# Decode attention over a paged cache: keys stored transposed by the host side, no key transposes in the kernel, four sequences scored in one step

## The chip, the cores and the metric

The kernel runs on one core of one Trainium2 chip. The metric is the device time of one launch in microseconds (us), the median of three runs. All arithmetic is 32-bit floating point.

## What is computed

One step of a one-layer decoder with two kinds of tokens: 512 prompt tokens and 32 sample tokens (8 sequences with 4 new tokens each). The sample tokens attend to a past of 1024 positions, which lies in pages of 128 rows, found through a page table. The reference, cut to the sample part that matters here:

```python
def mla_attend(q_lat, q_rope, q_pos, kv_row, k_pos):
    ckv, krope = kv_row[..., :128], kv_row[..., 128:]          # latent (key and value), rotary key (32)
    s = einsum('bthc,bkc->bhtk', q_lat, ckv) + einsum('bthr,bkr->bhtk', q_rope, krope)
    p = masked_softmax(s * MLA_SCALE, k_pos <= q_pos)
    return einsum('bhtk,bkc->bthc', p, ckv)
...
    mla_all = concatenate([cache_mla[page_table].reshape(B, 1024, 160), P['mla_row']], axis=1)
    o_lat = mla_attend(P['q_lat'], P['q_rope'], pos, mla_all, k_pos)
    ...  # the same form twice more: "sel" (selected blocks of cache_sel_kv, 1024 positions) and
         # "win" (state_win_kv, the last 512 positions), keys and values 2 groups x 64 wide
```

The rest is projections of all tokens, a compression of a third cache, causal attention of the prompt tokens (four branches), an output projection and a layer norm.

## The kernel before

The order of the work is written out once, by `plan()`, as a list of steps; every engine walks the same list and does its part of each step. TensorE therefore works strictly in the order of the list: where it waits at a step, everything behind that step waits too. Two lists are merged by `weave(a, b)`, which always takes the next step of the list whose share of weight done is smaller.

- First part (to about 286 us): products of all tokens with `w_in` (steps `proj`, in six column blocks), woven with the compression of the cache (`chunks`, `hid`, `cmpout`). `hid` of the last tile, number `PT`, is the last reader of the chunk buffers.
- Second part (about 286 to 527 us): the list `s`, the attention of the sample tokens, woven with the list `p`, the prompt attention of three branches, 72 units numbered 0 to 71 (steps `pscore`, `pturn`, `pvalue`; total weight 85.2).
- Third part (527 us to the end): the fourth prompt branch and the output projection.

The sample attention has six items: mla 0, mla 1, sel 0, win 0, sel 1, win 1. The number is a group of four sequences; 4 tokens x 8 heads x 4 sequences fill the 128 rows of a tile. An item reads the pages of its four sequences from SBUF. For each sequence b:

- `keys` (`turn_keys`, L934 to L955): the rows of the pages are turned by TensorE, eight 128x128 transposes for 1024 positions (four for win), and for mla eight more for the 32 rotary columns. ScalarE and VectorE copy the results from PSUM to `kt` and `krp` (`keys_out`).
- `score` (L957 to L974): per bank of 512 positions a product of 32 query columns with `kt` (L968 for mla, L971 for sel and win), and for mla one with `krp` (L969) that adds the rotary part. The result lands in 32 of the 128 partitions of the bank.

When all four are scored come `new` (the four new tokens), `min`, `exp`, `norm` (softmax, VectorE and ScalarE), and then, after the first scores of the next item, `probs` (transposes of the probabilities) and `pv` (`weigh`, L1021: products with the values, for each page four products in a row that write 32 partitions each). The steps `keys`, `score`, `probs` and `pv` are spread among the prompt units by their weights. The profile's lines are those of the statement that emits an instruction; all transposes are L803. A product of 32-bit numbers appears as two MATMUL instructions, a transpose as one.

All loads are issued by SyncE (SP), in its own fixed order. A page is one DMA: SP loads the page number into a register (`page`, L643), works out the address and issues the DMA (L667). 64 pages of `cache_mla` (80 KB each) go to the buffer `ring`, those of `cache_sel_kv` (128 KB each) and the windows to 2048-column slots of `ring` (0 to 4) and `wring` (5, 6) when these are free. SP's order: page loads for mla sequence 0; results out; a wait for the gates (L726, `gate_done`), 56 mla pages; 17 stores of rows; sel pages of two sequences; wait for `pv` of mla 0; sel pages of two; wait for `pv` of mla 1; windows and the next pages; and so on.

Of the kernel before, what the change touches and what calls it, by code (L numbers as in the profile page):

```python
# [15 lines left out]
P = 128  # L16
# [10 lines left out]
ST = PT  # L27
# [132 lines left out]
KEYS_T = {"mla": 4, "sel": 2, "win": 1}  # L160
# [10 lines left out]
def turn_parts(kind, *a):  # L171

    if kind == "keys":
        return (KEYS_T[a[0]] + 1) // 2
    return (PAGES_OF[a[0]] // 4 + 2) // 2 if kind == "probs" else 0


def plan():
# [33 lines left out]

    cmp += [([("keys", *ITEMS[0], b, part)], 1) for b in range(2) for part in range(2)]
# [3 lines left out]
    s = [([("qhead",)], 1), ([("wuk", 0)], 1), ([("wuk", 1)], 1), ([("qlat",)], 1.5), ([("zrecip", *seq[-1])], .5)]  # L217
# [4 lines left out]
    for n, x in enumerate(ITEMS):  # L222
        last = ITEMS[n - 1] if n else None
        nxt = ITEMS[n + 1] if n + 1 < len(ITEMS) else None
        body = [([("score", *x, 0)], 1)]
        if last:
            body.append(([("probs", *last)], 1))
        body.append(([("score", *x, 1)], 1))
        if last:
            body.append(([("pv", *last)], 2))  # L230
        body += [([("keys", *x, 2)], 1.5), ([("keys", *x, 3)], 1.5), ([("score", *x, 2)], 1), ([("new", *x)], .5),
                 ([("score", *x, 3)], 1), ([("min", *x)], 1.5)]
        body += [([("keys", *nxt, 0)] if nxt else [], 1.5), ([("exp", *x)], 1.5),
                 ([("keys", *nxt, 1)] if nxt else [], 1.5), ([("norm", *x)], 1.5)]
        if last and last[0] == "sel":

            g = last[1]
            body.insert(8, ([("kup", 2 * g)], .6))
            body.insert(10, ([("kup", 2 * g + 1)], .6))
        if last and last[0] != "sel":  # L240
            body.insert(6, ([("oturn", "sel" if last[0] == "win" else "mla", last[1])], 1))
        c = {("mla", 1): (0, 0), ("win", 0): (4, 1)}.get(x)
        if c:

            a, g = c
            mixed = body[:a]
            for j, step in enumerate(body[a:]):
                mixed.append(step)
                if j < 7:
                    mixed.append(compressed(g)[j])  # L250
            body = mixed
        if x == ("sel", 0):
            body.insert(9, ([("omla",)], 1))
        s += body
# [53 lines left out]
def a_uses(kind, *a):  # L308
    if kind == "score":
        return BANKS_OF[a[0]] if a[2] == 0 else 0  # L310
    if kind == "out":
        return int(a != (0, 1))
    return {"proj": 1, "qup": 2}.get(kind, 0)


def t_uses(kind, *a):
    if kind == "post":
        return 2 if a[0] == B_Q else 1
    if kind == "keys":
        return min(2, KEYS_T[a[0]] - 2 * a[3])  # L320
# [19 lines left out]
def build(nc, io):  # L340
# [16 lines left out]
    LOADS = [(("sel", 0, 2), 5, None), (("sel", 0, 3), 6, None), (("sel", 0, 0), 4, ("mla", 0)),  # L357
             (("sel", 0, 1), 3, ("mla", 0)), (("win", 0, 0), 2, ("mla", 1)), (("win", 0, 1), 1, ("mla", 1)),
             (("sel", 1, 0), 0, ("mla", 1)), (("sel", 1, 1), 4, ("sel", 0)), (("sel", 1, 2), 3, ("sel", 0)),
             (("sel", 1, 3), 6, ("sel", 0)), (("win", 1, 0), 2, ("win", 0)), (("win", 1, 1), 1, ("win", 0))]  # L360
    SLOT_OF = {what: k for what, k, _ in LOADS}

    def ring_landed(what):

        n = 0
        for w, k, _ in LOADS:
            if k == SLOT_OF[what]:
                n += 16 * (PAGES if w[0] == "sel" else 2)
                if w == what:
                    return n  # L370

    with ExitStack() as ctx:
# [93 lines left out]
        qnbd, qrbd = take(SR), take(SR)  # L466
        qlatT = take(SR)
        qrope = take(SR)
        krp = mid[0:ROPE, 2048:4096].rearrange("p (s n) -> p s n", s=2)
# [8 lines left out]
        kt = take(2048).rearrange("p (s n) -> p s n", s=2)  # L478
# [41 lines left out]
        lnr, warm = take(2), take(1)  # L520

# [16 lines left out]
        m_land = [sem(f"m_land{i}") for i in range(DEC_B)]  # L538
        r_land = [sem(f"r_land{i}") for i in range(7)]
# [70 lines left out]
        def slot(what):  # L610
            k = SLOT_OF[what]
            return ring[:, k * SLOT:(k + 1) * SLOT] if k < SLOTS else wring[:, (k - 3) * SLOT:(k - 2) * SLOT]

        def mla_pages(bb):

            w = PAGES * ROW
            at = SLOTS * SLOT - (bb + 1) * w
            return ring[:, at:at + w].rearrange("p (k n) -> p k n", k=PAGES)
# [10 lines left out]
        def _(sp):  # L629
# [12 lines left out]
            def page(b, k):  # L642
                return sp.value_load(ptab[0:1, b * PAGES + k:b * PAGES + k + 1], min_val=0,  # L643
                                     max_val=io["cache_mla"].shape[1] - 1)
# [19 lines left out]
            def load_pages(dst, landed, b, cache):  # L664
                for k in range(PAGES):
                    n = page(b, k)
                    sp.dma_start(dst[:, k, :], cache[bass.ds(n, 1)].rearrange("a t f -> (a t) f")).then_inc(landed, 16)  # L667
# [44 lines left out]
            load_pages(mla_pages(0), m_land[0], 0, io["cache_mla"][0])  # L712
# [19 lines left out]
            for b in range(1, DEC_B):  # L732
                if b == GB:
                    wait_full(sp, K, K.at("chunks", PT, 1, 1, j=1))
                load_pages(mla_pages(b), m_land[b], b, io["cache_mla"][0])
# [15 lines left out]
            for what, k, last in LOADS:  # L751
                if last is None:
                    wait_full(sp, A, A.at("proj", B_ZNSA, NT - 1))
                elif last[0] == "sel":
                    sp.wait_ge(sel_read, last[1] + 1)
                else:
                    wait_full(sp, O, O.at("pv", *(("sel", last[1]) if last[0] == "win" else last)))
                kind, g, b = what
                if kind == "sel":
                    load_pages(slot(what).rearrange("p (k n) -> p k n", k=PAGES), r_land[k], g * GB + b,  # L760
                               io["cache_sel_kv"][0].rearrange("n t k g d -> n t (k g d)"))
                else:
                    dst = slot(what).rearrange("p (b k n) -> p b k n", b=2, n=KVW)
                    for c in range(2):
                        src = io["state_win_kv"][0, g * GB + 2 * b + c].rearrange("(k p) z g d -> p k (z g d)", p=P)
                        sp.dma_start(dst[:, c], src).then_inc(r_land[k], 16)

            wait_full(sp, A, A.at("score", *ITEMS[-1], 0))
# [26 lines left out]
        def _(pe):  # L795
# [130 lines left out]
            def source(kind, g, b):  # L926

                if kind == "mla":
                    return mla_pages(g * GB + b)
                if kind == "sel":  # L930
                    return slot((kind, g, b)).rearrange("p (k n) -> p k n", k=PAGES)
                return slot((kind, g, b // 2)).rearrange("p (b k n) -> p b k n", b=2, k=4)[:, b % 2]

            def turn_keys(kind, g, b, part):  # L934

                if part == 0 and kind == "mla":
                    pe.wait_ge(m_land[g * GB + b], 16 * PAGES)
                elif part == 0:
                    what = (kind, g, b if kind == "sel" else b // 2)
                    pe.wait_ge(r_land[SLOT_OF[what]], ring_landed(what))  # L940
                src = source(kind, g, b)
                for j in range(2 * part, min(2 * part + 2, KEYS_T[kind])):

                    u = T.at("keys", kind, g, b, part, j=j % 2)
                    bank = claim(T, u)
                    for k in range(4):
                        page = src[:, 4 * (j % 2) + k, :]
                        out = bank[:, k * P:(k + 1) * P]
                        if kind != "mla":
                            ins = turn(out, page[:, 0:G * HD])  # L950
                        elif j < 2:
                            ins = turn(out, page[:, 0:KVL])
                        else:
                            ins = turn(out[0:ROPE], page[:, KVL:ROW])
                    ins.then_inc(T.full[u % T.n], 1)  # L955

            def score(kind, g, b):  # L957

                rc = slice(g * P + b * RB, g * P + (b + 1) * RB)
                u0 = A.at("score", kind, g, 0)  # L960
                for j in range(KEYS_T[kind]):
                    wait_copied(pe, T, T.at("keys", kind, g, b, j // 2, j=j % 2))
                for j in range(BANKS_OF[kind]):
                    u = u0 + j
                    out = (claim(A, u) if b == 0 else bank_of(A, u))[b * RB:(b + 1) * RB, :]
                    keys = slice(j * 512, (j + 1) * 512)
                    if kind == "mla":
# [1040 lines left out]
```

## Time and profile before

| | |
|---|---|
| median of 3 runs | 674.38 us (672.66 to 680.26) |
| span of the profiled execution | 675.0 us |
| TensorE busy | 609.6 us, 90% |
| VectorE / ScalarE / GpSimd busy | 286.9 / 214.3 / 93.7 us |
| mean granted TensorE clock | 0.960 |
| moved by DMA | 60.34 MB, mean 89 GB/s |

The profile is of one execution. Its span stands 0.6 us above the median, and nothing lies around it, so times of the span are compared with the median as they are. PE is TensorE (PEld its weight loads), DVE VectorE, ACT ScalarE, POOL GpSimd, SPq the queue of SyncE, which issues DMAs.

### The profile page before, as it was taken

Reading aid. Unit: us, or ns where it says so; the run is one execution under the profiler, and the core shown is the slowest. Engines: PE = TensorE matmul, PEld = TensorE weight load, DVE = VectorE, ACT = ScalarE, POOL = GpSimd, SP = SyncE. Lnnn points to the kernel's source line nnn. Section 1 sums busy time; section 2 is a strip of 40 time slices with the busy share of each in tenths; the row PEclk is TensorE's granted clock in tenths of the full one; section 3 lists DMA queues with packets and bytes.
Section 4 is the critical chain, followed back from the end, with each engine's and each line's share of the span. In section 5 each row is a group of like instructions: output and inputs, shape, how many; then the busy total and the mean of one; then the engine's idle time right before and its main releaser. Section 6 shows DMA issues by size and latency. Waiting matters only on the chain. (4 is left out here: it accounts for less than half of the span.)

```text
span 675.0 us, 10193 instructions
## 1 busy us (share of the span) xinstructions
PE 609.6 (90%) x3482; PEld 375.2 (56%) x3482; DVE 286.9 (43%) x758; ACT 214.3 (32%) x614; POOL 93.7 (14%) x175
## 2 busy tenths in 40 slices
PE   6889998978897999879999899999999898999995
PEld 3554554555566865554446366666566765465642
DVE  0122202263658455653345334445444345255335
ACT  1330102241324221242343243445245345053310
POOL 0114531110100320420010001021003121000000
PEclk9889997989897989959999989999999998999999
DMA  8916563368407512223302105032401701010101
GB/s 307 263 47 144 106 155 51 47 87 118 100 1 236 212 26 74 74 74 110 109 18 70 57 1 188 1 111 79 125 2 62 289 2 40 1 62 1 63 0 62
DMA packets 42381, 60.34 MB, mean 89 GB/s; under 512 B 8986, under 2 KB 34074, under 8 KB 41722
## 3 DMA queue, kind: packets, MB, share of 16 engines
q1 hardware_dynamic: 42330, 59.69, 32.3%
q8 instruction: 28, 0.46, 0.3%
q14 instruction: 23, 0.19, 0.1%
HBM read 55.43 MB, written 8.41 MB: 95 GB/s over the span
## 5 line engine op out<-in xcount | busy, mean ns | idle before, releaser
L828 PE MATMUL psum<-wring,bufA 128*128 128x512 f32 (+2 forms) x384 | 159.2, 570 | 2.0 <-DMA wring<-in_w_in 2.0
L828 PEld LDWEIGHTS psum<-wring,bufA 128*128 128x128 f32 x384 | 74.9, 200 | 72.8 <-issue 67.4
L1392 ACT ACTIVATE wring<-wring,small 128x128 f32<-128x128 f32 (+3 forms) x96 | 53.9, 561 | 160.4 <-DVE small L1675 160.0
L1675 DVE CUSTOM_DVE_ANT_0 wring<-psum,const 128x128 f32<-128x128 f32 (+3 forms) x96 | 46.6, 486 | 86.5 <-PE psum L1050 75.1
L803 PE MATMUL psum<-const,ring 128*128 128x128 f32 (+2 forms) x360 | 52.2, 281 | 24.7 <-ACT mid L590 11.8
L803 PEld LDWEIGHTS psum<-const,ring 128*128 128x128 f32 (+2 forms) x360 | 37.9, 138 | 38.6 <-ACT mid L590 13.7
L1278 PE MATMUL psum<-ring,comp 128*128 128x512 f32 x128 | 56.5, 595 | 1.5 <-issue 1.5
L803 PE MATMUL psum<-const,wring 128*128 128x128 f32 x272 | 49.6, 280 | 6.8 <-ACT wring L1471 3.9
L803 PEld LDWEIGHTS psum<-const,wring 128*128 128x128 f32 x272 | 34.2, 143 | 33.6 <-issue 18.5
L1050 PE MATMUL psum<-mid,qrT 128*128 128x128 f32 (+3 forms) x128 | 50.1, 475 | 2.2 <-DVE small L1669 2.2
L1081 PE MATMUL psum<-kv,wring 128*128 128x64 f32 x320 | 43.8, 268 | 1.0 <-DVE rtmp L1703 0.8
L590 DVE COPY mid<-psum 64x256 f32<-64x256 f32 (+1 forms) x80 | 30.5, 381 | 32.6 <-PE psum L803 31.7
L1081 PEld LDWEIGHTS psum<-kv,wring 128*128 128x128 f32 x320 | 41.7, 195 | 3.0 <-DVE rtmp L1703 1.9
L1278 PEld LDWEIGHTS psum<-ring,comp 128*128 128x128 f32 x128 | 23.8, 190 | 29.0 <-issue 29.0
L891 PE MATMUL psum<-mid,w1h 128*128 128x256 f32 (+1 forms) x160 | 33.8, 366 | 0.0
L1954 POOL TENSOR_TENSOR bufA<-bufA,rtmp 128x512 f32<-128x512 f32 x8 | 10.2, 1271 | 151.4 <-DVE rtmp L1703 151.4
L891 PEld LDWEIGHTS psum<-mid,w1h 128*128 128x128 f32 x160 | 28.5, 197 | 4.1 <-issue 1.0
L590 ACT COPY mid<-psum 64x256 f32<-64x256 f32 (+1 forms) x80 | 26.7, 334 | 12.2 <-PE psum L803 11.0
L1050 PEld LDWEIGHTS psum<-mid,qrT 128*128 128x128 f32 x128 | 20.6, 200 | 16.6 <-issue 13.3
L1334 ACT COPY zsil<-psum 128x512 f32<-128x512 f32 (+1 forms) x16 | 6.7, 422 | 62.0 <-PE psum L828 58.9
L1843 DVE SCALAR_TENSOR_TENSOR bufA<-bufA,psum 128x512 f32<-128x512 f32 x8 | 5.5, 688 | 48.2 <-PE psum L1278 48.2
L1817 DVE COPY wring<-psum 128x128 f32<-128x128 f32 (+3 forms) x52 | 24.5, 471 | 2.7 <-PE psum L803 2.5
(227 smaller groups left out, 811.3 us busy)
## 6 DMA issues: line engine op xcount, KB each, us to landing
wring<-in_w_in SPq DMA_DIRECT2D x4, 2048.0 KB, 8.6
ring<-in_cache_cmp_kv SPq DMA_DIRECT2D x64, 128.0 KB
ring<-in_cache_mla SPq DMA_DIRECT2D x64, 80.0 KB, 1.9
ring<-in_cache_sel_kv SPq DMA_DIRECT2D x40, 128.0 KB, 2.1
ring<-in_state_win_kv SPq DMA_DIRECT2D x8, 512.0 KB, 5.4
ring<-in_w_o SPq DMA_DIRECT2D x1, 4096.0 KB, 13.7
out_s_win<-in_state_win_kv SPq DMA_DIRECT2D x1, 4064.0 KB
wring<-in_cache_sel_kv SPq DMA_DIRECT2D x24, 128.0 KB, 2.1
```

The costliest lines, as they stand in the source:

```text
L590: ins = copy(chT[z * HD:(z + 1) * HD, k, g, 2 * j:2 * j + 2, 0:n], bank[g * HD:(g + 1) * HD, :, z, :])
L803: return pe.transpose(out, in_, ident[0:in_.shape[0], 0:in_.shape[0]])
L828: ins = pe.matmul(bank[:, 0:w], xT[:, c, t * P:(t + 1) * P], wr[:, b % 2, c, 0:w], start=(c == 0), stop=(c == KC - 1))
L891: ins = pe.matmul(out, w1[:, k, c, :, :].rearrange("p r e -> p (r e)"), chT[:, k, :, c, 0:n], start=(c == 0), stop=(c == 7))
L1050: ins = pe.matmul(bank[:, 0:keys], qrT3[:, hh, q], padK[:, int(kind == "pwin"), g, 0:keys], start=True, stop=True)
L1081: ins = pe.matmul(bank[:, h * HD:(h + 1) * HD], PTp[:, n % 4, j * P:(j + 1) * P], v, start=(j == 0), stop=(j == i))
L1278: ins = pe.matmul(bank, mixT[:, n % 2, c, :], wo[:, c, half * 512:(half + 1) * 512], start=(c == 0), stop=(c == KC - 1))
L1334: act.copy(z[:, c0:c1], src)
L1392: ins = act.activation(Pp[:, n % 4, 0:w], Pp[:, n % 4, 0:w], ACT.Exp, bias=nmp[:, k, h:h + 1], scale=-1.0, accum_out=lp[:, k, h:h + 1])
L1675: ins = dve.tensor_tensor_reduce(Pp[:, n % 4, 0:w], bank[:, 0:w], mask, -(MLA_SCALE if kind == "pmla" else NSA_SCALE), CLAMP, ALU.add, ALU ...
L1817: dve.tensor_copy(PTp[:, n % 4, 0:w], arrive(T, u)[:, 0:w]).then_inc(T.free[u % T.n], 1)
L1954: pool.tensor_tensor(acc, acc, otmp, ALU.add).then_inc(summed, 1)
```

## The change

The function `kernel()` now lays the caches out anew with numpy before the launch (`laid_out`): a page of mla or sel holds in its columns 0 to 127 the keys transposed (partition = feature, column = position) and in columns 128 to 255 the values as before; so 128 KB per page for both. The rotary keys are an array of their own, 32 x 128 (16 KB) per page. The windows are laid out in the same manner, 4 KB in a row per partition.

In the kernel the steps `keys` and their copies are gone. One `score` step per item does all four sequences, for each bank one product after the other into the four groups of 32 partitions. For mla the rotary part is one product per bank for all four sequences: `krp` now holds the rotary keys of the four sequences stacked in 4 x 32 partitions, and the query is block-diagonal (`qropebd`, zeroed by GpSimd, filled by VectorE in eight small copies). A page of mla needs more room, so all loads have new slots (`SLOT_OF`, eight slots, number 7 in `w1h`), and SP's order is new. In `plan()` the steps `keys` are gone and the weights of the remaining steps of `s` sum to 88.4.

```diff
-    cmp += [([("keys", *ITEMS[0], b, part)], 1) for b in range(2) for part in range(2)]
-    s = [([("qhead",)], 1), ([("wuk", 0)], 1), ([("wuk", 1)], 1), ([("qlat",)], 1.5), ([("zrecip", *seq[-1])], .5)]
+    s = [([("zrecip", *seq[-1])], .5), ([("qhead",)], 1), ([("wuk", 0)], 1), ([("wuk", 1)], 1), ([("qlat",)], 1.5)]
...
-        body = [([("score", *x, 0)], 1)]
+        body = [([("score", *x)], 2)]
         if last:
...
+            body += [([("probs", *last)], 1), ([("pv", *last)], 2)]
...
+        body += [([("new", *x)], .5), ([("min", *x)], 1.5), ([("exp", *x)], 1.5), ([("norm", *x)], 1.5)]
...
+    SLOT_OF = {("mla", 0, 0): 4, ("mla", 0, 1): 2, ("mla", 0, 2): 3, ("mla", 0, 3): 0,
+               ("mla", 1, 0): 1, ("mla", 1, 1): 7, ("mla", 1, 2): 5, ("mla", 1, 3): 6,
+               ("sel", 0, 0): 4, ("sel", 0, 1): 2, ("sel", 0, 2): 3, ("sel", 0, 3): 0,
+               ("win", 0, 0): 1, ("win", 0, 1): 7,
+               ("sel", 1, 0): 6, ("sel", 1, 1): 4, ("sel", 1, 2): 2, ("sel", 1, 3): 3,
+               ("win", 1, 0): 0, ("win", 1, 1): 1}
...
+            def load_item(kind, g, b):
...
+                for k in range(PAGES):
+                    n = page(g * GB + b, k)
+                    sp.dma_start(dst[:, k * 256:(k + 1) * 256],
+                                 io[kind + "T"][bass.ds(n, 1)].rearrange("a p f -> (a p) f")).then_inc(landed, 16)
+            def load_rope(g):
+                for b in range(GB):
+                    for k in range(PAGES):
+                        n = page(g * GB + b, k)
+                        sp.dma_start(krp[b * ROPE:(b + 1) * ROPE, g, k * P:(k + 1) * P],
+                                     io["ropeT"][bass.ds(n, 1)].rearrange("a p f -> (a p) f")).then_inc(rope_land[g], 16)
...
             wait_full(sp, K, K.at("chunks", PT - 1, 1, 1, j=1))
...
+            load_item("mla", 0, 1)
+            load_item("mla", 0, 2)
+            wait_full(sp, K, K.at("chunks", PT, 1, 1, j=1))
+            load_item("mla", 0, 3)
+            load_item("mla", 1, 0)
+            wait_full(sp, B, B.at("hid", PT, 0))
+            load_rope(0)
+            load_item("mla", 1, 1)
+            load_rope(1)
             for t in range(NT):
...
+            wait_full(sp, A, A.at("proj", B_ZNSA, NT - 1))
+            load_item("mla", 1, 2)
+            load_item("mla", 1, 3)
+            wait_full(sp, O, O.at("pv", "mla", 0))
+            for b in range(GB):
+                load_item("sel", 0, b)
+            wait_full(sp, O, O.at("pv", "mla", 1))
+            for b in range(2):
+                load_item("win", 0, b)
+            load_item("sel", 1, 0)
+            sp.wait_ge(sel_read, 1)
+            for b in range(1, GB):
+                load_item("sel", 1, b)
+            load_item("win", 1, 0)
+            wait_full(sp, O, O.at("pv", "sel", 0))
+            load_item("win", 1, 1)
...
+            def score(kind, g):
+                u0, n = A.at("score", kind, g), BANKS_OF[kind]
+                banks = [claim(A, u0 + j) for j in range(n)]
                 if kind == "mla":
...
+                    pe.wait_ge(rope_land[g], 16 * GB * PAGES)
+                    for j in range(n):
+                        pe.matmul(banks[j], qropebd[:, g * P:(g + 1) * P], krp[:, g, j * 512:(j + 1) * 512],
+                                  start=True, stop=False)
+                for b in range(GB):
+                    what = (kind, g, b // 2 if kind == "win" else b)
                     pe.wait_ge(r_land[SLOT_OF[what]], ring_landed(what))
...
+                q = qlatT if kind == "mla" else qrbd
+                for j in range(n):
+                    for b in range(GB):
+                        ins = pe.matmul(banks[j][b * RB:(b + 1) * RB, :], q[:, g * P + b * RB:g * P + (b + 1) * RB],
+                                        source(kind, g, b)[:, 4 * j:4 * j + 4, 0:P], start=(kind != "mla"), stop=True)
+                    ins.then_inc(A.full[(u0 + j) % A.n], 1)
```

## Rows read from the trace of the kernel before

**Rows 1.** The page, part 1: busy time and share of each engine
```profile
PE 609.6 (90%) x3482; PEld 375.2 (56%) x3482; DVE 286.9 (43%) x758; ACT 214.3 (32%) x614; POOL 93.7 (14%) x175
```

**Rows 2.** Engines by stretch: stretch, its length, busy us (x instructions), granted clock, DMA share, GB/s
```profile
343.10:359.90 16.80, 16.23 (x124) 7.21 (x122) 6.99 (x29) 5.38 (x23) 2.53 (x2) 1.00 0.01 1
359.90:399.40 39.50, 35.07 (x204) 23.50 (x201) 17.73 (x73) 16.12 (x56) 1.28 (x1) 0.96 0.19 54
399.40:408.30 8.90, 8.57 (x91) 4.58 (x90) 1.26 (x3) 2.10 (x7) 0.00 (x0) 1.00 0.01 2
408.30:430.50 22.20, 21.31 (x132) 14.13 (x129) 12.92 (x40) 9.77 (x26) 2.55 (x2) 1.00 0.45 143
430.50:438.30 7.80, 7.47 (x98) 4.66 (x98) 1.73 (x4) 2.51 (x7) 0.00 (x0) 1.00 0.01 2
438.30:467.80 29.50, 28.21 (x179) 19.47 (x172) 15.33 (x64) 15.08 (x47) 3.54 (x5) 1.00 0.37 108
467.80:475.30 7.50, 7.50 (x56) 3.29 (x56) 2.74 (x10) 2.68 (x6) 2.53 (x2) 1.00 0.01 3
475.30:527.00 51.70, 50.47 (x352) 31.87 (x350) 23.46 (x64) 21.34 (x46) 5.97 (x10) 1.00 0.20 63
527.00:675.00 148.00, 130.17 (x655) 81.98 (x654) 65.75 (x159) 46.17 (x116) 9.84 (x17) 0.98 0.16 59
```

**Rows 3.** TensorE groups with shapes: count, busy us, mean ns, idle before
```profile
L971 PE MATMUL psum<-w1h,bufA 128*32 128x512 f32 x48 | 23.6, 600 | 0.0
L968 PE MATMUL psum<-w1h,bufA 128*32 128x512 f32 x32 | 17.6, 633 | 0.0
L969 PE MATMUL psum<-mid,bufA 32*32 32x512 f32 x32 | 16.9, 606 | 0.0
L803 PE MATMUL psum<-const,ring 128*32 128x128 f32 x64 | 9.2, 275 | 4.0 <-ACT w1h L1366 2.0 <-DVE w1h L1623 1.7 <-ACT wring L1471 0.3
```

**Rows 4.** TensorE in order of time: start us, length us, what, count
```profile
307.18 1.04 PE L968 MATMUL psum<-w1h,bufA 128*32 128x512 f32 x2
...
311.07 0.49 PE L1050 MATMUL psum<-mid,qrT 128*128 128x128 f32 x2
...
399.37 1.90 PE L971 MATMUL psum<-w1h,bufA 128*32 128x512 f32 x4
401.21 1.09 PE L803 MATMUL psum<-const,bufA 128*128 128x128 f32 x8
...
406.42 1.96 PE L1021 MATMUL psum<-ring,w1h 128*32 128x128 f32 x64
```

**Rows 5.** The statement L1284, four column groups with 256 columns each
```profile
L1284 PE MATMUL psum<-ring,comp x64: 379/379/403, 553.2 to 556.5; 128*32 128x256 f32 x64
```

**Rows 6.** SyncE's DMA issues in order of time: start us, length us, what, count
```profile
249.17 0.38 SPq L729 DMA_DIRECT2D small<-gate_rows  x1
250.54 61.23 SPq L667 DMA_DIRECT2D ring<-in_cache_mla  x56
311.81 0.43 SPq L742 DMA_DIRECT2D out_p_sel<-kv  x1
...
317.41 2.69 SPq L748 DMA_DIRECT2D out_s_win<-kv  x8
321.11 17.13 SPq L667 DMA_DIRECT2D wring<-in_cache_sel_kv  x16
...
408.44 2.05 SPq L766 DMA_DIRECT2D ring<-in_state_win_kv  x4
```

**Rows 7.** Page loads by statement (ns min/median/max), and a page's time to landing
```profile
L643 SPq TENSOR_LOAD <-ptab x192: 263/271/655, 47.5 to 464.0; - x192
L667 SPq DMA_DIRECT2D ring<-in_cache_mla x56: 332/333/497, 250.5 to 311.4; - x56
...
DMA to landing us min/median/max: 1.8/1.9/3.0
```

**Rows 8.** Engines by stretch, as in rows 2, around 292 us
```profile
292.00:296.00 4.00, 2.43 (x12) 1.82 (x10) 0.49 (x4) 3.57 (x18) 0.69 (x2) 0.50 0.26 64
296.00:300.00 4.00, 4.00 (x18) 3.76 (x19) 0.50 (x3) 0.79 (x2) 0.00 (x0) 0.50 0.31 82
```

More of the change, by code:

```diff
@@ L223, in plan @@
         last = ITEMS[n - 1] if n else None
-        nxt = ITEMS[n + 1] if n + 1 < len(ITEMS) else None
-        body = [([("score", *x, 0)], 1)]
+        body = [([("score", *x)], 2)]
         if last:
[L227 to L242, printed above, removed]
+            body += [([("probs", *last)], 1), ([("pv", *last)], 2)]
+            if last[0] == "sel":
+                body += [([("kup", 2 * last[1])], .6), ([("kup", 2 * last[1] + 1)], .6)]
+            else:
+                body.append(([("oturn", "sel" if last[0] == "win" else "mla", last[1])], 1))
+        body += [([("new", *x)], .5), ([("min", *x)], 1.5), ([("exp", *x)], 1.5), ([("norm", *x)], 1.5)]
+        c = {("mla", 1): (0, 0), ("win", 0): (3, 1)}.get(x)
         if c:
             a, g = c
[L246 to L251, printed above, removed]
+            mixed, extra = body[:a], compressed(g)
+            for step in body[a:]:
+                mixed += [step, *extra[:1]]
+                extra = extra[1:]
+            body = mixed + extra
         if x == ("sel", 0):
-            body.insert(9, ([("omla",)], 1))
+            body.append(([("omla",)], 1))
         s += body
@@ L309, in a_uses @@
     if kind == "score":
-        return BANKS_OF[a[0]] if a[2] == 0 else 0
+        return BANKS_OF[a[0]]
     if kind == "out":
@@ L356, in build @@
     SLOT, SLOTS = 2048, 5
[L357 to L361, printed above, removed]
+    SLOT_OF = {("mla", 0, 0): 4, ("mla", 0, 1): 2, ("mla", 0, 2): 3, ("mla", 0, 3): 0,
[4 more added lines that the diff above has]
+               ("win", 1, 0): 0, ("win", 1, 1): 1}
     def ring_landed(what):
         n = 0
-        for w, k, _ in LOADS:
+        for w, k in SLOT_OF.items():
             if k == SLOT_OF[what]:
-                n += 16 * (PAGES if w[0] == "sel" else 2)
+                n += 16 * (2 if w[0] == "win" else PAGES)
                 if w == what:
@@ L749, in _ @@
                                      kv3[b * DEC_T:(b + 1) * DEC_T, t, 2 * KVW:]).then_inc(rows_out, 16)
[L751 to L768, printed above, removed]
+            wait_full(sp, A, A.at("proj", B_ZNSA, NT - 1))
[14 more added lines that the diff above has]
+            load_item("win", 1, 1)
+            wait_full(sp, A, A.at("score", *ITEMS[-1]))
             sp.dma_start(lng, io["ln_g"][0].partition_broadcast(P)).then_inc(ln_in, 16)
@@ L926, in source @@
             def source(kind, g, b):
-                if kind == "mla":
[L929 to L939, printed above, removed]
-                    pe.wait_ge(r_land[SLOT_OF[what]], ring_landed(what))
[L941 to L967, printed above, removed]
-                        pe.matmul(out, qlatT[:, rc], kt[:, b % 2, keys], start=True, stop=False)
-                        ins = pe.matmul(out, qrope[0:ROPE, rc], krp[:, b % 2, keys], start=False, stop=True)
-                    else:
-                        ins = pe.matmul(out, qrbd[:, rc], kt[:, b % 2, keys], start=True, stop=True)
-                    if b == GB - 1:
-                        ins.then_inc(A.full[u % A.n], 1)
+                if kind == "win":
+                    return slot((kind, g, b // 2)).rearrange("p (b k n) -> p b k n", b=2, k=4)[:, b % 2]
@@ L1021, in weigh @@
                         ins = pe.matmul(out[b * RB:(b + 1) * RB, 0:P], PTs[:, k, b * RB:(b + 1) * RB],
-                                        source(kind, g, b)[:, k, v], start=False, stop=last and kind != "sel")
+                                        source(kind, g, b)[:, k, P:], start=False, stop=last and kind != "sel")
                 ins.then_inc(sel_read if kind == "sel" else O.full[u % O.n], 1)
@@ L1151, in _ @@
                     ins.then_inc(S.full[u % S.n], 1)
-                elif kind == "keys":
-                    turn_keys(*a)
                 elif kind == "score":
-                    if step == ("score", "mla", 0, 0):
+                    if step == ("score", "mla", 0):
                         wait_copied(pe, S, S.at("qlat"))
-                    if step == ("score", "sel", 0, 0):
+                    if step == ("score", "sel", 0):
                         pe.wait_ge(bd_ready, 1)
```

103 lines of the change are left out of this document (48 added, 55 removed).

## The prediction, made before the change was run

> **What bounds the kernel now.** I began with the page: TensorE is busy for 609.6 of 675.0 us [rows 1]. Then I cut the second part of the kernel at the starts of the `score` steps and the ends of the `pv` steps, and asked for the engines' busy time in each stretch: TensorE is busy for nearly all of every stretch there, VectorE and ScalarE for about half [rows 2]. So TensorE sets the time, and each microsecond taken from it counts, as long as it doesn't wait instead. The groups by shape say what can be taken [rows 3], the order of time gives the pitch of an instruction (the reader should look at distances between starts, since single durations overlap) [rows 4]. Last I read the queue that nobody waits for at present: SyncE's. It issues the 56 mla pages in one run from 250.5 to 311.8 us, 1.107 us a page [rows 6], though a page lands 1.9 us after its issue [rows 7]. It is the issue that sets the rate (a register load of 0.27 us, address arithmetic, and 0.33 us for the DMA itself), not the transfer.
>
> **What is removed from TensorE.** Scores of one mla sequence: 8 instructions from 307.18 to 311.07, 3.89 us; eight sequences, 31.1 us. Scores of sel and win: 48 instructions [rows 3] at 1.84 us for four [rows 4], 22.1 us. Key transposes: 8x16 for mla, 8x8 for sel, 8x4 for win, 224; eight take 1.09 us with a tail of 0.27 [rows 4], so 0.12 each, 27 us. Together 80 us.
>
> **What is added.** The rotary product is 128 columns wide: 4 instructions per group at 0.43 us (four L971 rows of 0.6 us end within 1.90), 1.7 us. The other scores go in turn into four column groups. The rows before have no 512-column case of this; the nearest is L1284: 64 instructions of 256 columns in 3.7 us, 58 ns each though one lasts 379 [rows 5], and 64 of 128 columns in 1.96 us [rows 4]. Both are four at a time. So 16 instructions of 512 columns take 16 x 0.116 = 1.85 us; if they didn't overlap they would take 6.9. An mla group costs 3.6 us, sel 1.85, win 0.93: 12.7 us in all. VectorE's eight small copies of the query and GpSimd's memset lie before the first score, which will wait for something else anyway (next part); they cost nothing. The same holds for VectorE's and ScalarE's key copies, which vanish: neither engine is the limit. If TensorE never waited, the time would be 675.0 - 80 + 12.7 = 608 us.
>
> **What is added to SyncE.** 64 page loads more, for the rotary keys. They are small (16 KB), but each needs its register load and its arithmetic. I take 1.107 us as for the others; a DMA with fewer rows is not much cheaper to issue (the eight L748 DMAs of four rows take 0.34 us each [rows 6], no less than the 0.33 of a page), so the bounds are 1.04 and 1.2. 70 us more on a queue that before had about 10 us in hand. The Trainium skill (DMA: Bandwidth & Descriptors, Issuing engines are not separate DMA queues) says that the time to initiate a DMA "is usually small relative to the DMA itself". By that the rotary pages would be nearly free, which is rival (a) below; the rows of SyncE say otherwise, since its pages follow each other at the pace of the issue. The same page's Rules for kernel authors say that under 64 KB a transfer is mostly overhead, and there the trace agrees.
>
> **When the keys are there.** The first page after the gates is issued at 250.5 us [rows 6]. The gates come from a product in the first part that moves ahead of a few compression steps (their weights no longer include `keys`); I put the first issue at 249. Then in SP's order: 16 pages, 16 pages, 32 rotary pages, 8 pages, 32 rotary pages: 104 x 1.107 = 115.1, to 364.1; the 17 stores, 9.3 us (311.81 to 321.11 [rows 6]), to 373.4; 16 pages, to 391.1; the last lands at 392. None of SP's waits among them is late. Rotary pages of group 0 are in after 64 pages, at 321. TensorE comes to the first score at about 300 us and so waits some 20 us, then works for 15 us (3.6 for the score, the rest prompt units 8 to 19) and comes to `score` of mla 1 at about 336. This step needs all four sequences and the second rotary group: it waits until 392, 56 us, and all prompt work queued behind it waits too. Nothing that happened before matters then.
>
> **From there on.** Weights place the steps: `score` of mla 1 has 12 of 88.4 before it, 13.6% of the prompt list, unit 19; worked out likewise, the later steps stand within one prompt unit of where they stood before. So each stretch of rows 2 holds the same work, less scores and keys. (1) 343.1 to 359.9, to the end of `pv` mla 0: 16.8 - 7.8 + 3.6 + 0.8 for one unit more = 13.4; the end is at 405.4. (2) SP waited for just this and now issues all 32 sel pages: 0.8 + 31 x 1.107 + 1.9 = 37.0, landed at 442.4. TensorE meanwhile has 39.5 - 7.8 - 48 x 0.12 = 25.9 us of work, to 431.3, and waits 11 us. (3) 399.4 to 408.3: 8.9 - 3.7 + 1.85 + 1.6 for one unit = 8.7, `pv` mla 1 ends at 451.1; windows (4 x 0.5 [rows 6]) and 8 pages are issued by 462. (4) 408.3 to 430.5: 22.2 - 3.7 - 24 x 0.12 less two units at 1.6 = 12.4, to 463.5; the windows are there. (5) 430.5 to 438.3: 7.8 - 1.85 + 0.93 + 1.6 = 8.5, to 472.0, which releases slots for 24 pages: 0.8 + 23 x 1.107 + 1.9 = 28.2, to 500.2. (6) 438.3 to 467.8: 29.5 - 1.85 - 2.9 = 24.8, to 496.8; wait 3.4. (7) 467.8 to 475.3: 5.7. (8) 475.3 to 527: 51.7 - 7.4 - 32 x 0.12 + 0.93 = 41.4. The second part ends at 547.3 instead of 527, the last part stays 148.0 [rows 2]: 695.3 us.
>
> To this comes the clock. After the quiet stretch before 296 us TensorE ran at the lower level (1.2 GHz) while it was busy, from 296 to about 303 [rows 8], which lost nearly 4 us. Behind the wait of 56 us, and less behind those of 11 and 3, I expect the same: 6 us in all (bounds 0 and 11). The idle time within the stretches may grow, since prompt units have less between them (up to 10), or shrink by the 4 us in which the rotary transposes waited for their copies [rows 3]; I leave it. 695.3 + 6 = 701 us. The span of before stands at 675.0 against a median of 674.38, so the forecast for the median is the same.
>
> **The rivals.** (a) The rotary pages cost SyncE next to nothing. Then the pages for mla 1 are there at 392 - 70 = 322 us, when TensorE (first score at 300, 15 us of work) asks for them at 315; of the waits 7, 11 and 3 us remain, since the sel pages still wait for `pv`, and 608 + 21 gives 629 us. The skill's sentence above speaks for it. Against it: register load and arithmetic take over half a microsecond for every page whatever its size [rows 7]. It would be decided at the first score, which must then start near 300 us. 4%. (b) The queue is late, but only once: after the wait for mla 1 the rest runs without waits and at full clock, and the vanished key waits give 4 us back. The eight stretches sum to 140.8 us; 392 + 140.8 + 148 = 681 us, 677 with the 4 us. For it: the stretches behind are races (25.9 against 37.0, 24.8 against 28.2). Against it: 11 us is more than a shift of some units can hide. This is the case within 1%: 7%. (c) The scores in four column groups don't overlap at 512 columns: 5 us more for mla 1 and for each sel, 2.5 for each win, 20 us, while SP's issues wait for `pv` each time, so almost nothing of it is hidden: 720 us. Against it rows 4 and 5. 6%. (d) The forecast, 83%, between 686 and 716.
>
> **The numbers.** Range: below, the page pitch at 1.04 for the rotary pages (4 us), no clock loss (6) and 4 us of vanished idle give 687; above, 11 us for the clock and 10 for units that wait for ScalarE give 716, a pitch of 1.2 another 6, and (c) 720. I take 684 to 720. The measurement tells apart about 1% (7 us): faster by more 4%, within 1% 7%, slower by more 89%.
>
> **What would show it.** A gap of about 20 us in TensorE before the first `score`, released by a DMA into `mid`, and one of over 50 us before the first score of mla 1, released by a load into `wring`; SyncE issuing without a pause from 249 to 391 us, 64 of them into `mid` at about 1.1 us; a gap of about 11 us before sel 0. Wrong at once would be: rotary pages at well under 1 us; the score of mla 1 near 336; a second part that is shorter than before; or score instructions of 512 columns at 0.43 us each instead of 0.12.

## The result and the profile after

The changed kernel takes 693.79 us (median of 4 runs, 692.85 to 695.06) against 673.52 us for the kernel before beside it (672.38 to 680.26): ratio 1.0284, 95% interval 1.0218 to 1.0351. It is slower, by 20 us, though TensorE is busy for 56 us less. The profiled execution has a span of 692.6 us. Single runs of a kernel stand apart by their granted clock (in experiment 5 662.67 and 666.38 us against 673.58 and 674.06); medians and ranges here hold all runs, and the ratios leave out the runs of the second kind.

The page of the changed kernel, busy time of each engine (before: [rows 1]) and its slices of time:

```profile
PE 553.7 (80%) x3234; PEld 357.2 (52%) x3234; DVE 275.5 (40%) x744; ACT 195.6 (28%) x582; POOL 93.6 (14%) x176
...
PE   6999998999879997637022982999799898999995
...
PEclk9999988999999998557555995999999999999999
```

No engine is busier than before, and the kernel is slower: the time went into waiting. The hole in the middle of the PE line is 300 to 380 us, and the granted clock is low in and behind it. What TensorE waited for, the longest first, by the view of waits (total us, how often, longest):

```profile
PE psum L939 <- DMA mid<-in_ropeT: 35.3, 2, 24.7
PE psum L947 <- DMA wring<-in_mlaT: 21.8, 1, 21.8
PE psum L947 <- DMA ring<-in_selT: 18.4, 2, 15.3
PE psum L803 <- ACT wring L1433: 9.4, 14, 2.1
```

The first three rows are new; before the change TensorE had no wait for a page of keys. They add up to 75.5 us, in five places. The first two are those of mla 0 (10.6) and mla 1 (24.7 for the rotary keys, then 21.8 for the last two sequences), the third those of sel 0 (15.3) and sel 1 (3.0). Waiting grew by more than the 20 us, because the work shrank at the same time. SyncE's queue in order of time, to be held against [rows 6]:

```profile
234.00 0.39 SPq L724 DMA_DIRECT2D small<-gate_rows  x1
235.37 35.02 SPq L654 DMA_DIRECT2D ring<-in_mlaT  x32
271.16 34.83 SPq L661 DMA_DIRECT2D mid<-in_ropeT  x32
306.75 7.99 SPq L654 DMA_DIRECT2D w1h<-in_mlaT  x8
315.51 34.19 SPq L661 DMA_DIRECT2D mid<-in_ropeT  x32
349.74 0.68 SPq L742 DMA_DIRECT2D out_p_sel<-kv  x1
...
354.45 2.70 SPq L748 DMA_DIRECT2D out_s_win<-kv  x8
358.15 16.76 SPq L654 DMA_DIRECT2D wring<-in_mlaT  x16
391.62 35.14 SPq L654 DMA_DIRECT2D ring<-in_selT  x32
```

SyncE issues without a pause of more than about 1 us from 235 to 375 us. A rotary page of 16 KB takes it 1.09 to 1.11 us (34.83 us less 0.32 is 31 steps of 1.11; the second group gives 1.09), as much as a page of 128 KB (1.12 and 1.09). And TensorE in order of time at the end of the hole:

```profile
351.26 3.67 PE L939 MATMUL psum<-mid,bufA 128*128 128x512 f32 x4 [24.72 <-DMA mid<-in_ropeT]
376.73 1.03 PE L947 MATMUL psum<-ring,bufA 128*32 128x512 f32 x1 [21.79 <-DMA wring<-in_mlaT]
376.73 1.06 PE L947 MATMUL psum<-w1h,bufA 128*32 128x512 f32 x1
376.74 1.07 PE L947 MATMUL psum<-wring,bufA 128*32 128x512 f32 x2
```

The rotary product of mla 1 starts 1.9 us after the last rotary page was issued, then TensorE sits in the middle of the step until the last page of `wring` is in. The last three rows also show the four column groups at work together: four instructions, one for each sequence, start within 10 ns.

Cut at the places that answer to those of [rows 2], the part behind the hole looks like this:

```profile
376.70:390.90 14.20, 13.65 (x127) 8.13 (x128) 6.26 (x25) 4.27 (x16) 2.54 (x2) 0.81 0.01 2
390.90:428.50 37.60, 20.63 (x135) 17.73 (x135) 14.01 (x70) 13.18 (x51) 1.27 (x1) 0.79 0.38 112
428.50:439.70 11.20, 10.51 (x106) 5.72 (x107) 3.22 (x10) 2.31 (x7) 0.84 (x1) 0.79 0.01 1
439.70:452.50 12.80, 11.74 (x80) 8.66 (x80) 8.66 (x29) 6.37 (x18) 1.71 (x2) 1.00 0.70 246
452.50:461.90 9.40, 8.33 (x115) 5.91 (x114) 2.43 (x7) 2.87 (x9) 0.00 (x0) 1.00 0.02 3
461.90:490.20 28.30, 24.81 (x142) 18.00 (x143) 16.37 (x67) 13.66 (x45) 4.86 (x7) 0.94 0.41 115
490.20:499.70 9.50, 8.57 (x66) 3.90 (x67) 2.88 (x6) 1.77 (x4) 1.22 (x1) 0.82 0.26 103
499.70:546.30 46.60, 42.25 (x307) 29.36 (x307) 22.46 (x61) 17.83 (x40) 5.97 (x10) 0.93 0.14 48
```

The second and the sixth row are the stretches that SyncE sets: TensorE is busy for 20.6 and 24.8 us, and SyncE's issue of the next pages alone takes 35.1 us (`in_selT` x32 above) and 25.7 us (x24, from 462.7), so that the stretches last 37.6 and 28.3.

### The profile page after: what moved, and what is told of

It reads as the page before. It is cut to its first block and busy times, and to the rows that moved or that the text cites. A ratio compares the mean times of both kernels' runs of the same rounds, so it can differ in the third digit from the quotient of the medians.

```text
span 692.6 us, 10001 instructions
## 1 busy us (share of the span) xinstructions
PE 553.7 (80%) x3234; PEld 357.2 (52%) x3234; DVE 275.5 (40%) x744; ACT 195.6 (28%) x582; POOL 93.6 (14%) x176
## 5 line engine op out<-in xcount | busy, mean ns | idle before, releaser
L1630 DVE CUSTOM_DVE_ANT_0 wring<-psum,const 128x128 f32<-128x128 f32 (+3 forms) x96 | 46.5, 487 | 158.5 <-PE psum L1026 146.8
L1026 PE MATMUL psum<-mid,qrT 128*128 128x128 f32 (+3 forms) x128 | 55.6, 520 | 8.4 <-DVE small L1624 5.9
L803 PE MATMUL psum<-const,wring 128*128 128x128 f32 x248 | 47.6, 288 | 6.4 <-ACT wring L1433 4.8
L1057 PE MATMUL psum<-kv,wring 128*128 128x64 f32 x320 | 46.0, 277 | 3.6 <-DVE rtmp L1658 2.0
L1057 PEld LDWEIGHTS psum<-kv,wring 128*128 128x128 f32 x320 | 43.9, 204 | 6.5 <-DVE rtmp L1658 2.9
L947 PE MATMUL psum<-ring,bufA 128*32 128x512 f32 x60 | 13.9, 792 | 37.1 <-DMA wring<-in_mlaT 21.8
L891 PE MATMUL psum<-mid,w1h 128*128 128x256 f32 (+1 forms) x160 | 35.6, 379 | 0.0
L939 PE MATMUL psum<-mid,bufA 128*128 128x512 f32 x8 | 7.0, 1035 | 35.3 <-DMA mid<-in_ropeT 35.3
L1026 PEld LDWEIGHTS psum<-mid,qrT 128*128 128x128 f32 x128 | 23.1, 220 | 21.9 <-issue 10.0
L803 PE MATMUL psum<-const,ring 128*128 128x128 f32 (+1 forms) x160 | 21.5, 275 | 9.6 <-ACT mid L574 8.8
L1020 PE MATMUL psum<-wring,ring 96*128 96x128 f32 (+3 forms) x64 | 24.0, 456 | 1.8 <-DVE small L1630 1.8
## 6 DMA issues: line engine op xcount, KB each, us to landing
ring<-in_w_o SPq DMA_DIRECT2D x1, 4096.0 KB, 13.7
```

The source lines that it names most:

```text
L803: return pe.transpose(out, in_, ident[0:in_.shape[0], 0:in_.shape[0]])
L891: ins = pe.matmul(out, w1[:, k, c, :, :].rearrange("p r e -> p (r e)"), chT[:, k, :, c, 0:n], start=(c == 0), stop=(c == 7))
L947: ins = pe.matmul(banks[j][b * RB:(b + 1) * RB, :], q[:, g * P + b * RB:g * P + (b + 1) * RB], source(kind, g, b)[:, 4 * j:4 * j + 4, 0:P] ...
L1020: ins = pe.matmul(bank[:, 0:keys], QT[:, i % 2, h, :], KT[:, h, 0:keys], start=True, stop=True)
L1026: ins = pe.matmul(bank[:, 0:keys], qrT3[:, hh, q], padK[:, int(kind == "pwin"), g, 0:keys], start=True, stop=True)
L1057: ins = pe.matmul(bank[:, h * HD:(h + 1) * HD], PTp[:, n % 4, j * P:(j + 1) * P], v, start=(j == 0), stop=(j == i))
```

## Experiments

The theory: TensorE waits for SyncE's instructions, a fixed price per page whatever its size; where a page train starts (the gates, the ends of `pv`) and how many issues stand in it sets the second part. The rivals: transfers, not issues; the score step itself; the order of the first part. Ratios are to the kernel before, run again beside the experiments: 674.94 us for 1 to 4, 676.41 us for 5 to 7. Cuts in the diffs are marked with three dots.

**1. The rotary keys without their look-ups.**

```diff
                 for b in range(GB):
-                    for k in range(PAGES):
-                        n = page(g * GB + b, k)
-                        sp.dma_start(krp[b * ROPE:(b + 1) * ROPE, g, k * P:(k + 1) * P],
-                                     io["ropeT"][bass.ds(n, 1)]...).then_inc(rope_land[g], 16)
+                    p0 = (g * GB + b) * PAGES
+                    sp.dma_start(krp[b * ROPE:(b + 1) * ROPE, g, :].rearrange("p (k n) -> p k n", k=PAGES),
+                                 io["ropeT"][p0:p0 + PAGES].rearrange("k p f -> p k f")).then_inc(rope_land[g], 16)
...
-                    pe.wait_ge(rope_land[g], 16 * GB * PAGES)
+                    pe.wait_ge(rope_land[g], 16 * GB)
```

This kernel leaves out the look-up of the rotary pages: it reads fixed ones, so its mla scores are not those of the pages in the table.

> The changed kernel, but the rotary keys of a group come in 4 DMAs from fixed pages, not in 32 looked up in the page table (the look-up of the rotary pages is left out; bytes, buffers and waits are the same). Theory, SyncE's issue of 64 rotary pages is what TensorE waits for: SyncE has all of mla 1 issued by about 311 us instead of 375, TensorE comes to its score at about 316 and waits for nothing there or at mla 0; the waits of 15 and 3 us for sel stay. 692.6 - 10.6 - 24.7 - 21.8 = 635, less up to 3 for the clock: 630 to 638 us. Rival, the wait is for the pages of 128 KB or their buffers, the rotary pages only happen to lie before them: over 660 us. Rival, the loss is in the score step itself: about 690 us.

Measured: 634.26 us (ratio to before 0.944, interval 0.934 to 0.955), span 631.0. Its waits:

```profile
PE psum L946 <- DMA ring<-in_selT: 22.2, 2, 16.9
PE psum L802 <- ACT wring L1432: 9.4, 14, 2.1
```

The waits at mla 0 and mla 1 are gone, with the same bytes and the same buffers; the two for sel are still there. SyncE has issued all of mla 1 by 308.8 us. So 56 issues and 64 look-ups fewer bring 60 us (693.79 to 634.26), and the rivals "pages of 128 KB" and "score step" fall. Transfers were not what was late in the changed kernel either; while SyncE issued the first rotary train, the DMA engines were almost idle (a share of 0.06):

```profile
272.50:307.50 35.00, 16.62 (x88) 13.53 (x81) 14.00 (x50) 10.14 (x44) 6.46 (x11) 0.55 0.06 16
```

How much of a rotary page's 1.1 us is the look-up and how much the DMA, this experiment doesn't say, since it takes away both; experiment 5 does. The spans differ by 61.6 us, the waits for keys by 75.5 - 22.2 = 53.3. The other 8 us are the clock: the same 3234 instructions keep TensorE busy for 553.7 us in the changed kernel and for 545.3 us here (mean granted clock 0.892 and 0.935).

**2. The weights of the first part as before.**

```diff
     cmp += [([("pad", 0)], .5), ([("pad", 1)], .5)]
+    cmp += [([], 1)] * 4
```

> The changed kernel with four empty weights where the steps keys of the first part stood, so that the products of the first part are placed as in the kernel before. Theory, the gates came 15 us earlier after the change because the list without keys moves the products ahead, and SyncE's page train starts at the gates: gates at 243 to 247 us instead of 232.6, everything behind later by as much, 702 to 707 us. Rival, the gates' time was a difference between two executions or of the load of the chunks: gates within 4 us of 232.6 and at most 697 us.

Measured: 709.99 us (ratio 1.049, interval 1.038 to 1.060), span 708.0. SyncE's queue of this kernel:

```profile
247.74 0.39 SPq L725 DMA_DIRECT2D small<-gate_rows  x1
249.11 34.55 SPq L655 DMA_DIRECT2D ring<-in_mlaT  x32
```

The first page is issued at 249.1 instead of 235.4 us, 13.7 later, and the span is 15.4 longer. So the earlier gates are the work of the weights, and the start of the page train goes into the time nearly one for one. The time is 3 us above what I had written. Where the 13.7 us come from the stretches tell in part, cut at the end of the product that stands before the gates' block and at the end of the last gate product. The changed kernel, then this one:

```profile
0.00:196.60 196.60, 177.86 (x911) 105.72 (x912) 64.75 (x129) 49.40 (x129) 40.35 (x92) 0.97 0.53 122
196.60:231.10 34.50, 31.00 (x219) 25.37 (x218) 23.45 (x46) 11.18 (x38) 8.88 (x22) 0.95 0.66 238
...
0.00:203.20 203.20, 178.76 (x911) 105.31 (x912) 64.76 (x129) 49.86 (x129) 40.34 (x92) 0.95 0.51 118
203.20:243.40 40.20, 35.29 (x235) 28.36 (x235) 26.45 (x52) 13.25 (x47) 8.95 (x22) 0.88 0.57 205
```

In the second stretch, 5.7 us, steps have changed places: without `keys` in the list, two `chunks` steps of the last tile, with `hexp` and `hsilu` of the tile before, come behind the last gate product instead of before it. The first stretch, 6.6 us, has the same 911 instructions in both; there the other order costs waits and clock, and 1.7 us of it are there at 45 us already (load of `w_in` at 45.4 against 43.6), where the two lists don't differ yet. So some 2 of the 13.7 us may be the spread between executions.

**3. Stores behind the pages.** Only the block of 17 stores changes its place on SyncE's queue: the last 16 mla pages, with their wait, now come before it.

```diff
             load_rope(1)
+            wait_full(sp, A, A.at("proj", B_ZNSA, NT - 1))
+            load_item("mla", 1, 2)
+            load_item("mla", 1, 3)
             for t in range(NT):
...
-            wait_full(sp, A, A.at("proj", B_ZNSA, NT - 1))
-            load_item("mla", 1, 2)
-            load_item("mla", 1, 3)
             wait_full(sp, O, O.at("pv", "mla", 0))
```

> The changed kernel with the 17 stores of rows moved on SyncE's queue from before to behind the last 16 mla pages. Theory (issue order on one queue sets the start of mla 1): mla 1 starts 8 to 9 us earlier, 683 to 685 us. Rival (transfers, not issues, are late): the same time, 691 to 694 us.

Measured: span 683.8, but 689.27 us as the median of 4 (685.65 to 692.49), ratio 1.023 (1.0146 to 1.0314). The wait for `wring` fell as it should:

```profile
PE psum L939 <- DMA mid<-in_ropeT: 35.3, 2, 24.7
PE psum L947 <- DMA ring<-in_selT: 19.0, 2, 14.3
PE psum L947 <- DMA wring<-in_mlaT: 14.1, 1, 14.1
```

21.8 became 14.1, 7.7 us. The median shows less of it than the profiled execution and lies 4 us above the 683 to 685 that I had written, and its interval overlaps that of the changed kernel: the trace supports the theory, the times alone wouldn't decide it.

**4. Scores ordered by sequence.**

```diff
-                for j in range(n):
-                    for b in range(GB):
+                for b in range(GB):
+                    for j in range(n):
...
-                    ins.then_inc(A.full[(u0 + j) % A.n], 1)
+                        if b == GB - 1:
+                            ins.then_inc(A.full[(u0 + j) % A.n], 1)
```

> The changed kernel with the score products ordered by sequence first and bank second, so that two (win: one) products in a row go to the same group of 32 partitions. Theory, the 16 instructions of a score take 1.9 us because four neighbours in the list run at once: now 5 to 7 us for each mla and sel score, hidden only at mla 0; about +5 for mla 1, sel 0 and sel 1, nothing for win, 705 to 710 us. Rival, the array overlaps them in any order: 1.9 us each and 691 to 695 us.

Measured: 695.51 us (692.26 to 697.22), ratio 1.029 (1.021 to 1.038), no different from the changed kernel. My theory of this one fell. TensorE in order of time, the score of mla 0:

```profile
309.20 2.04 PE L947 MATMUL psum<-ring,bufA 128*32 128x512 f32 x16
```

and of mla 1, where the buffers tell the sequences apart (`ring` is the first, `w1h` the second):

```profile
374.87 1.03 PE L947 MATMUL psum<-ring,bufA 128*32 128x512 f32 x1 [21.56 <-DMA wring<-in_mlaT]
374.88 1.06 PE L947 MATMUL psum<-w1h,bufA 128*32 128x512 f32 x1
374.89 1.07 PE L947 MATMUL psum<-wring,bufA 128*32 128x512 f32 x2
375.69 1.06 PE L947 MATMUL psum<-ring,bufA 128*32 128x512 f32 x1
```

In the program the four instructions for `ring` stand in a row and the four for `w1h` behind them. In the trace the first of each starts at the same time, and the second of `ring` only 0.8 us later. So the four column groups don't wait for one another in the order of the list, at least where their 16 instructions stand in one row as here. At mla 0 the 16 take 2.04 us here and 1.92 in the changed kernel; but experiment 5 has the interleaved order and takes 2.06 there, so this isn't an effect of the order either. In the kernel before, the sequences' scores stood apart, with transposes and prompt units between them, and four instructions took the 1.90 us [rows 4] that 16 take now.

**5. One look-up for two issues.** SyncE only, the same work: `load_item` issues the rotary page with the register it holds, for sequence 3 of group 0 and all of group 1; stores as in experiment 3. The order of the rest of the queue is in the expectation.

```diff
...
                 for k in range(PAGES):
                     n = page(g * GB + b, k)
                     sp.dma_start(dst[:, k * 256:(k + 1) * 256],
                                  io[kind + "T"][bass.ds(n, 1)]...).then_inc(landed, 16)
+                    if rope:
+                        sp.dma_start(krp[b * ROPE:(b + 1) * ROPE, g, k * P:(k + 1) * P],
+                                     io["ropeT"][bass.ds(n, 1)]...).then_inc(rope_land[g], 16)
...
```

> The changed kernel with another order on SyncE's queue only, the same work: the rotary pages of five of the eight sequences are issued right behind the page of the same number, with the register that is loaded already; the rotary keys of group 0 come before the pages of group 1; the 17 stores come behind all mla pages. Theory (SyncE's instructions set the start): a page with its rotary page takes 1.09 + 0.38 us instead of 2.18. From the gates (235): 16 pages to 253, 8 double to 265, 24 rotary to 291, 32 double to 338. No wait before mla 0 (TensorE comes at 297), mla 1 starts at 340 instead of 376.7: 692.6 - 37 = 656, less up to 4 for the clock: 651 to 658 us, still a wait of about 24 us at mla 1. Rival (transfers or landings, not SyncE's instructions, set the pace): a double page costs about 2.2 us as before, and only the stores' 9 us are gained: 683 to 690 us.

Measured: 669.98 us (662.67 to 674.06), span 664.6; before, beside it, 676.41. The mechanism holds, the size was off by 9 us in the span (664.6 for 656). SyncE's queue:

```profile
295.88 0.35 SPq L654 DMA_DIRECT2D ring<-in_mlaT  x1
296.42 0.32 SPq L657 DMA_DIRECT2D mid<-in_ropeT  x1
297.49 0.35 SPq L654 DMA_DIRECT2D ring<-in_mlaT  x1
```

Two pages with one look-up take 1.61 us, not 1.47. The second issue needs 0.53: 0.32 for the DMA, 0.07 for register operations of its own (FUSED_REGOPS 37 ns, MOVE 29 ns), and the trace doesn't name the rest. So of a looked-up page's 1.1 us about half is the look-up. Forty second issues cost some 5 us more than I had counted; TensorE starts mla 1 at 348 instead of 340, after a single wait of 31.8 us, and none at mla 0. Against the kernel before beside it (671.58 to 682.29) the gain isn't clear of noise; against the 693.79 of the changed kernel it is.

**6. A second queue.** As 5, but the rotary pages of group 1 are looked up and issued by GpSimd:

```diff
             silu(B_ZNSA, NT - 1)
...
+            for b in range(GB):
+                for k in range(PAGES):
+                    at = (GB + b) * PAGES + k
+                    n = pool.value_load(ptab[0:1, at:at + 1], ...)
+                    pool.dma_start(krp[b * ROPE:(b + 1) * ROPE, 1, k * P:(k + 1) * P],
+                                   io["ropeT"][bass.ds(n, 1)]...).then_inc(rope_land[1], 16)
```

> The same, but the 32 rotary pages of group 1 are looked up and issued by GpSimd, behind its last silu of the first part (about 290 us). Theory: SyncE has its last mla page out at 326; if GpSimd needs about 1.1 us for a page it is done at 325 to 330, and mla 1 starts at about 330: 641 to 648 us. Rival: GpSimd takes 2 us or more for a page, mla 1 starts at 355 or later, 665 us or more.

Measured: 646.09 us (643.32 to 651.43), ratio 0.960 (0.949 to 0.971). GpSimd starts at 284 us and needs 1.14 us a page, 1.21 with the pauses in its train (32 pages, 284.25 to 321.77). The waits:

```profile
PE psum L949 <- DMA ring<-in_selT: 16.9, 2, 13.3
...
PE psum L941 <- DMA mid<-in_ropeT: 7.4, 1, 7.4
```

**7. Both queues for sel too.** GpSimd also issues two of the four sequences of sel 0 (behind `pv` of mla 0) and of sel 1 (behind `sel_read`):

```diff
...
+                if step == ("pv", "mla", 0):
+                    wait_full(pool, O, O.at(*step))
+                    pool_sel(0, (2, 3))
+                if step == ("pv", "sel", 0):
+                    pool.wait_ge(sel_read, 1)
+                    pool_sel(1, (2, 3))
```

> The same as the run before, and GpSimd also issues the pages of two of the four sequences of sel 0 and of sel 1, behind the same waits as SyncE. Theory: the 37 us from the end of pv of mla 0 to the last sel page become about 20, less than the 22 us of work that TensorE has, and the 28 us before sel 1 about 20 as well: the waits of 15 and 3 us go, 623 to 631 us. Rival: GpSimd sits in its page loop when VectorE and the prompt units need its sums, VectorE and then TensorE wait for it, and the gain is eaten: 640 us or more.

Measured: 633.42 us (631.76 to 641.55), ratio 0.938 (0.927 to 0.950), 2.4 us above my range. This version beats both kernels: 43 us less than the one before beside it, 60 less than the changed one.

```profile
PE psum L941 <- DMA mid<-in_ropeT: 9.7, 1, 9.7
...
PE psum L952 <- DMA ring<-in_selT: 7.5, 2, 4.7
```

The wait at sel 0 fell from 13.3 to 4.7 us, not to nothing. The queue that was late there is GpSimd's:

```profile
347.99 0.54 POOL L1916 DMA_DIRECT2D ring<-in_selT  x1 [0.61 <-issue]
351.16 0.54 POOL L1916 DMA_DIRECT2D ring<-in_selT  x1 [2.64 <-issue]
```

SyncE has its 16 pages out at 357.1 us, GpSimd its own only at 363.0, with a pause of 2.6 us before the eighth page and one of 2.2 us before the last; what it did in them the trace doesn't show. TensorE starts sel 0 at 364.9. The rival, that prompt units wait for GpSimd's sums until the gain is eaten (640 us or more), didn't occur.

## Why the prediction was right, step by step

**The direction and its cause** held. The two parts of the sum were both there: TensorE's busy time fell by 55.9 us, and SyncE's queue put waits of 75.5 us in its place. Forecast were 80 - 12.7 = 67; in experiment 1, the same work without the two long holes, the busy time fell by 64.3 (609.6 to 545.3), and the other 8.4 us are the same instructions at the lower clock. Experiment 1 shows that the 64 rotary issues are the cause, and experiments 5 and 6 show it again in kernels that read the pages of the table.

**The price of a rotary page**, taken as 1.107 with bounds of 1.04 and 1.2, is 1.09 to 1.11 us. The whole train (120 pages and the stores) was forecast at 142.1 us and took 139.5 (235.4 to 374.9). The sentence of the Trainium skill (DMA: Bandwidth & Descriptors, Issuing engines are not separate DMA queues), that the time to initiate a DMA is "usually small relative to the DMA itself", doesn't hold for this queue: a rotary page lands 1.7 us after its issue, but the next one follows only 1.1 us later, and it is the latter that adds up. The other half of that sentence, that issuing from several engines saves the time on the sequencer, is just what experiments 6 and 7 use.

**The start of the train was the step that failed.** I put it 1.5 us ahead of before, at 249; it was at 235.4. That the gates' product "moves ahead of a few compression steps" was right, but I took this for 1 or 2 us without adding it up. Experiment 2 gives 13.7 us for the whole effect of the weights: 5.7 where steps change places with that product, and most of the rest in waits and clock before it. The train started 14 us earlier than forecast, and mla 1 was scored at 376.7 instead of 392. TensorE reached mla 0 at 297 and mla 1 at 326.5; the waits there were 10.6 and 46.5 us, where 20 and 56 were forecast.

**Behind mla 1** the stretches were forecast and measured as: 13.4 and 14.2; 37.0 and 37.6; 8.7 and 11.2; 12.4 and 12.8; 8.5 and 9.4; 28.2 and 28.3; 5.7 and 9.5; 41.4 and 46.6; the last part 148.0 and 146.3. The two that SyncE sets are right within 1 us, the last part was 1.7 us too long, and the others were too short: 303.3 against 315.9 in all. I had added 6 us for the clock; 6.6 more were missing. Experiment 1 divides the 12.6 us, since it runs the same steps without the two long holes. Sums of the nine stretches from the score of mla 1 to the end, the changed kernel and experiment 1 (its first stretch starts at 319.2):

```profile
sum 315.90, PE 268.96 PEld 178.53 DVE 142.05 ACT 108.33 POOL 28.25; mean PE 29.88 PEld 19.84 DVE 15.78 ACT 12.04 POOL 3.14
...
sum 311.80, PE 261.11 PEld 173.79 DVE 142.04 ACT 108.18 POOL 28.22; mean PE 29.01 PEld 19.31 DVE 15.78 ACT 12.02 POOL 3.14
```

So 4.1 us are the price of the long holes, by way of the clock. Right behind the second one TensorE runs at the lower level (1.2 GHz; it had done nothing for 21.8 us), and the 16 score instructions take 3.6 us where they took 1.92 at mla 0:

```profile
376.70:380.00 3.30, 3.27 (x16) 0.68 (x16) 0.00 (x0) 0.00 (x0) 0.00 (x0) 0.50 0.00 0
```

TensorE is busy for 7.9 us longer (269.0 against 261.1), but almost half of it falls where it would have waited for sel anyway (18.4 us of waits against 22.2). The other 8.5 us are there without the long holes, so I had the stretches too short: about 3 are idle time in the last one, where TensorE is idle for 4.4 of 46.6 us (4.4 of 45.3 in experiment 1) and was for 1.2 of 51.7 before [rows 2]. It waits there for copies and sums of ScalarE and VectorE. That was named as a cause with a bound of 10; leaving it at nothing was too little. The remaining 5 or so no run separates.

The two errors have opposite signs, 15 us too late and 7 us too short; that is why 701 lies only 7 us above 693.8. That the median came so near is partly luck. The range isn't: with the first error alone the sum gives 686, with the second alone 708, both inside 684 to 720.

**The rivals.** (a), 629 us if the rotary pages cost SyncE next to nothing, didn't occur. Experiment 1 makes its condition true by leaving out 56 of the issues, and its span of 631.0 us is near the price; less its waits of 22.2 it is 609 us, where the sum without any wait was 608. So the sum of removed and added work on TensorE was right, and the rival wrong only in what it took SyncE for. (b) didn't occur: both later races were lost, by 15.3 and 3.0 us (11 and 3.4 forecast). (c) didn't occur: 16 score instructions took 1.92 us (1.85 forecast, from [rows 5]).

## What to carry to other kernels

Count the issues on a queue as you count the instructions of an engine: here a looked-up page costs its issuer 1.1 us whether it holds 16, 80 or 128 KB, and 64 small ones in front of something needed turned some 64 us less work on the busiest engine into a loss of 20. When TensorE's work shrinks, ask of each load train where it starts, how long it is, and how much work lies beside it; a train that was hidden with little room to spare, as here, becomes the next bound. And a change of weights in a merged list moves steps far from the ones that were taken out: look where it puts the step that starts the train. An idle engine's queue was a cheap cure: a better order on SyncE and a third of the pages issued from GpSimd (64 of 192) brought back 60 us.

## What the runs showed of the hardware that I had not expected

Products for different column groups are not held to the order of the list: with four instructions in a row for each group, the first ones of all four groups still started within 45 ns, and 16 of 512 columns took 2.04 us (experiment 4), against 1.92 and 2.06 in the interleaved order (changed kernel, experiment 5). GpSimd issues a looked-up page in 1.14 us, or 1.21 with its pauses, nearly as fast as SyncE in 1.09 (experiment 6). A second DMA with a register that is loaded already costs SyncE 0.53 us (experiment 5). A rotary page of 16 KB landed 1.7 us after its issue, one of 128 KB 2.0 us.
